# Two transformer layers on one core: the last expert item ahead of the next layer's first weight conversion, closing statistics on ScalarE, opening turns swapped

## The chip, the core and the metric

The kernel runs on one core of one Trainium2 chip. The core has TensorE (PE, matrix products and 128x128 turns), VectorE (DVE), ScalarE (ACT), GpSimd (POOL) and SyncE (SP), which here only issues DMAs. The metric is device time in microseconds (us), lower is better. The engines run their own instruction streams and wait for each other through semaphores.

## What is computed

Two layers of a hybrid backbone over 128 context tokens and 128 latent tokens (two "streams", s = 0 and 1), model width 1024. What matters of the reference, per layer:

```python
x <- LN(alpha*x + gate1 * MIX(mod1(x)))     # attention, Mamba scan and gMLP branches, from one projection w_in
x <- LN(alpha*x + gate2 * HMOE(mod2(x)))    # 4 groups x 8 experts, top 2 within one group

def layer_norm(x, g, b):
    mu = jnp.mean(xf, -1, keepdims=True)
    var = jnp.mean(jnp.square(xf - mu), -1, keepdims=True)
    y = (xf - mu) * lax.rsqrt(var + LN_EPS)
    return y * g + b
```

`mod1(x)` is `x * (1 + sc1) + sh1`, where shift and scale come from the conditioning vector times `w_ada`. The outputs are both streams after layer 1, and keys, values and scan states of each layer.

## The kernel before

**Program.** Each engine has one hand-ordered stream. Semaphores carry absolute counts. A plan (`make_plan`, from L141) gives each PSUM result a name and one of eight banks; `bank_full` waits until PE has filled it, `frees` hands it back.

**Opening of layer 0.** PE multiplies the conditioning with eight pieces of `w_ada` into bank 4. ScalarE copies the result out (`take_row`, L1553). PE then turns stream 0 of x (`turn_x`, eight 128x128 turns, which wait for the load of x), picks the modulation rows (`turn_mod`, L927), and runs six idle matmuls, `keep_busy` "busy2", whose result nobody reads. VectorE makes the modulation (L1893, L1943), ScalarE applies it (L1590) and rounds the result (L1597), and the q projection begins.

**Weights.** `w_in`, `w_branch` and `w_o` come in pieces of 1 MB into four raw slots. ScalarE copies a piece to fp32r (`wh`, the high part, L1568), VectorE subtracts it from the raw piece (`wl`, the low part, L1893), and both go through PE. `part_high` and `part_low` announce the parts; a raw slot can be loaded again once its low part is made. SyncE issues loads in order (L693).

**Expert items.** The channel mixer of a layer is 33 items (32 experts of 64 seats and one further tile). In an item PE multiplies with w1 and w3 (`up`, 32 matmuls of 128x256), adds the item before to the result banks (`scatter`), turns the hidden rows, and multiplies with w2 (`down`, eight matmuls of 128x512). ScalarE makes `sil` (L1838), `hidT` (L1840) and the high part `ygh` of the result (L1845); VectorE makes `hid` (L2645), the selections and the low part `ygl` (L1893). From item 28 on, the streams branch on whether more than one further tile is needed (`arms`): `one_more` is items 28 to 32, `few` those and six more. Each arm ends in a branch to the common code `done`.

**Seam of the layers.** In layer 0, ScalarE's `one_more` runs items 28 to 31, then `next_piece(0)` (the conversion of the first `w_in` piece of layer 1, which waits for its load), then item 32, then `next_piece(1)`. VectorE's runs item 32 and makes that piece's low part right behind `hid` of the item. Then come the residual (L1893 product with the gains, L2018 sum), row statistics (`sampled`, `spread`), ScalarE's root and scaling, and the turns of layer 1.

**Closing.** After item 32 of layer 1, VectorE makes product and sum of stream 0 (`x_last`), then of stream 1. ScalarE takes the statistics of stream 0 by sums of activations (L1875 to L1881); VectorE those of stream 1 by two L2022 instructions. ScalarE loads the table of the square root (L1631) and takes both roots. VectorE then finishes each stream: L2039 over the whole row, a reciprocal, and L2046 by halves, each half announced to SyncE, which stores it (L787).

Of the kernel before, what the change touches and what calls it, by code (L numbers as in the profile page):

```python
# [7 lines left out]
F32 = mybir.dt.float32  # L8
# [127 lines left out]
def make_plan(l):  # L136
# [23 lines left out]
    if l:  # L160
        plan.pop()
        plan.append(("busy1", 7))
# [157 lines left out]
def hybrid_backbone(nc, A, O):  # L320

    with ExitStack() as ctx:
# [314 lines left out]
        def arms(eng, who, l, waited, early, one_more, few):  # L637

            eng.wait_ge(need_ready, l + 1)
            eng.sem_inc(waited, 1)  # L640
            needed = eng.value_load(need[0:1, 0:1], min_val=0, max_val=1)
            one, two, done = [f"{who}_{l}_{name}" for name in ("one", "two", "done")]
            eng.br_cond(needed > 0, two, one).branch_hint(early)
            with nc.body(two, valid_engines=[eng.engine]):
                few()
                eng.br(done)
            with nc.body(one, valid_engines=[eng.engine]):
                one_more()
                eng.br(done)
            nc.switch_bb(done)  # L650
# [263 lines left out]
        def _(pe):  # L914
# [206 lines left out]
            for l in range(L):  # L1121
# [13 lines left out]
                if l == 0:  # L1135
                    turn_x(l, "x1T", (0,))
                    turn_mod(l, 0, "adaT0")
                    keep_busy(l, "busy2", 6)
                else:
                    keep_busy(l, "busy1", 10)  # L1140
                    turn_x(l, "x1T", (0,))
                    keep_busy(l, "busy2", 4)
# [399 lines left out]
        def _(act):  # L1542
# [31 lines left out]
            for l in range(L):  # L1574
# [259 lines left out]
                def items(run, first, end):  # L1834

                    for k in range(first, end):
                        act.wait_ge(up_done, run.items + k + 1)
                        A_(sil[:, :], bank[UP_BANK][:, 0:P], ACT.Silu).then_inc(sil_done, run.step(k, MAIN - 1))  # L1838
                        act.wait_ge(hid_turned, run.items + k + 1)
                        A_(hidT[:, :], bank[UP_BANK][:, 256:256 + P], ACT.Copy).then_inc(hidT_ready, run.step(k, MAIN - 1))  # L1840
                        if k + 1 < run.n:
                            take_seats(run, k + 1)
                            weigh(run, k + 1)
                        act.wait_ge(down_done, run.items + k + 1)
                        A_(ygh[:, :], bank[DOWN_BANK][:, :], ACT.Copy).then_inc(y_high, run.step(k, MAIN - 1))  # L1845
# [6 lines left out]
                def one_more():  # L1852
                    items(lasts[l], BRANCH_AT, MAIN - 1)
                    next_piece(0)
                    items(lasts[l], MAIN - 1, MAIN)
# [17 lines left out]
                else:  # L1873
                    act.wait_ge(x_last, 1)
                    A_(merged[:, 0, :], x[:, 0, :], ACT.Identity, accum_out=small[:, 0:1])  # L1875
                    act.drain().then_inc(row_sum, 1)
                    act.wait_ge(row_sum, 1)
                    A_(small[:, 1:2], small[:, 0:1], ACT.Copy, scale=-1.0 / D)
                    act.drain().then_inc(row_mean, 1)
                    act.wait_ge(row_mean, 1)  # L1880
                    A_(merged[:, 0, :], x[:, 0, :], ACT.Square, bias=small[:, 1:2], accum_out=small[:, 2:3])  # L1881
                    act.drain().then_inc(squares, 1)
                    square_root(4, l, slice(1, 2))
                    square_root(5, l, slice(0, 1))
# [3 lines left out]
        def _(dve):  # L1888
# [9 lines left out]
            V.memset(cT[:, :, :], 0.0)  # L1898
            drain()
# [68 lines left out]
            for l in range(L):  # L1968
# [37 lines left out]
                def residual(out, n):  # L2006
# [31 lines left out]
                    def finished(s, mean, shifted):  # L2038
                        V.scalar_tensor_tensor(out=x[:, s, :], in0=x[:, s, :], scalar=mean, in1=lnrow[:, 0, :], op0=shifted, op1=ALU.mult)  # L2039
                        drain()  # L2040
                        dve.wait_ge(root_done, 6 * l + 6 - s)
                        V.reciprocal(root[:, s:s + 1], root[:, s:s + 1])
                        drain()
                        for h in range(2):
                            hs = slice(h * 512, (h + 1) * 512)
                            V.scalar_tensor_tensor(out=x[:, s, hs], in0=x[:, s, hs], scalar=root[:, s:s + 1], in1=lnrow[:, 1, hs],  # L2046
# [3 lines left out]
                    if last:  # L2050
                        added(0).then_inc(x_last, 1)
                        product(1)
                        added(1)
                        sampled(1, 0)
                        sampled(1, 1)
                        spread(1)
                        dve.wait_ge(lnload, 2 * L * 16)
                        dve.wait_ge(squares, 1)
                        V.tensor_scalar(root[:, 0:1], small[:, 2:3], 1.0 / D, EPS, ALU.mult, ALU.add)
                        drain().then_inc(var_ready, 1)  # L2060
                        finished(0, small[:, 1:2], ALU.add)
                        finished(1, mean_var[:, 1, 0:1], ALU.subtract)
# [578 lines left out]
                def items(run, first, end, last_item=None):  # L2641

                    for k in range(first, end):
# [3 lines left out]
                        if last_item and k == end - 1:  # L2647
                            last_item()
# [4 lines left out]
                        if k + 2 < run.n:  # L2653
                            weigh(run, k + 2)
                        dve.wait_ge(y_high, run.items + k + 1)
# [18 lines left out]
                def next_piece():  # L2674
                    if l < L - 1:
                        cut[l + 1] = 0
                        convert_to(l + 1, 0)

                def one_more():
                    items(lasts[l], BRANCH_AT, MAIN, next_piece)  # L2680

                def few():
# [7 lines left out]
                    next_piece()  # L2690
# [54 lines left out]
```

## Time and profile before

| | us |
|---|---|
| three timed runs: lowest, median, highest | 1181.81, 1183.7, 1186.22 |
| the profiled execution's own time | 1179.19 |
| its span, first to last instruction | 1177.1 |
| PE busy | 1091.4 (93%) |
| DVE, ACT, POOL busy | 617.9 (52%), 455.7 (39%), 66.7 (6%) |
| mean granted TensorE clock, share of full | 0.977 |

The page gives busy time by engine and a chain of work that ended last. The timeline lists instructions in order of time: start, length, engine, line and operation, output<-input, count, and in brackets how long the engine stood idle before it and what released it. "issue" is waiting for nothing that the profile shows. L12 is line 12 of the kernel before.

### The profile page before, as it was taken

To read this page: it belongs to the slowest core of one execution; us is meant where nothing else is said; L and a number is where in the kernel's file an instruction comes from. 1 tells how busy PE (TensorE), PEld (TensorE's weight loads), DVE (VectorE), ACT (ScalarE), POOL (GpSimd) and SP (SyncE) were. 2 spreads that over 40 slices of the span, in tenths; PEclk is the share of its full clock that TensorE was granted. 3 is DMA by queue.
4 is the path that set the end of the run, shared out by engine and by line. 5 is a ranking of instruction groups with operands and counts; after the bars stand their busy time and mean duration, and the time that the engine had idled before them with its cause. 6 is when DMAs were issued, how large, how long until landed. Compare 5 with 4: busy or idle time off the path is not lost.

```text
span 1177.1 us, 18118 instructions
## 1 busy us (share of the span) xinstructions
PE 1091.4 (93%) x6869; PEld 762.6 (65%) x6869; DVE 617.9 (52%) x1218; ACT 455.7 (39%) x818; POOL 66.7 (6%) x113
## 2 busy tenths in 40 slices
PE   4999999999989999999879999999998999999993
PEld 0767778787766655555547777778776655555551
DVE  0654757788654442222267475678877344322224
ACT  0624455454343333333254344645523333333322
POOL 0400100100100000000002000010000000000000
PEclk8899999999999999999989999999999999999997
DMA  9997774554899999999939877446358799999991
GB/s 352 309 327 281 272 279 147 181 205 166 325 402 408 410 408 408 408 409 408 404 139 304 301 288 278 160 158 211 129 220 347 256 411 408 409 409 409 408 409 74
DMA packets 107981, 360.10 MB, mean 306 GB/s; under 512 B 9220, under 2 KB 12768, under 8 KB 99696
## 3 DMA queue, kind: packets, MB, share of 16 engines
q1 hardware_dynamic: 97392, 301.48, 67.2%
q0 software_dynamic: 10496, 57.39, 14.0%
q8 instruction: 57, 0.93, 0.3%
q14 instruction: 36, 0.29, 0.1%
HBM read 356.13 MB, written 3.74 MB: 306 GB/s over the span
## 4 chain that ended last, share of the span: by engine, by line
PE 61%; DVE 13%; DMA 9%; ACT 7%; issue 5%; DVEq 3%; SPq 1%; ACTq 1%
PE bank L927 58%; DMA raw<-in_w_in 4%; DVE wl L1893 3%; PE bank L930 3%; ACT wh L1568 3%; DMA first<-in_w_ada 2%; ACT hidT L1840 1%; DMA raw<-in_moe_w 1%; DMA adaw<-in_w_ada 1%; DVE merged L1893 1%; DVEq L2248 1%; SPq L715 1%; DVE tmp L1893 1%; DVE tmp L2232 1%; DVE seg L2372 1%
## 5 line engine op out<-in xcount | busy, mean ns | idle before, releaser
L1893 DVE TENSOR_TENSOR wl<-raw,wh 128x2048 fp32r<-128x2048 f32 (+1 forms) x76 | 169.1, 2236 | 61.3 <-ACT wh L1568 60.1
L1568 ACT ACTIVATE wh<-raw 128x2048 fp32r<-128x2048 f32 (+1 forms) x76 | 142.6, 1877 | 81.5 <-PE bank L927 41.9
L927 PE MATMUL bank<-wh,hTh 128*128 128x512 f32 x448 | 126.8, 403 | 1.4 <-ACT merged L1590 1.4
L927 PE MATMUL bank<-raw,xg 128*64 128x256 f32 x1088 | 124.7, 379 | 0.4 <-DMA raw<-in_moe_w 0.4
L927 PE MATMUL bank<-wh,hTl 128*128 128x512 f32 x448 | 122.4, 393 | 0.5 <-DVE hTl L1893 0.5
L927 PE MATMUL bank<-wl,hTh 128*128 128x512 f32 x448 | 121.5, 391 | 0.0
L927 PEld LDWEIGHTS bank<-raw,xg 128*64 128x64 f32 x1088 | 91.9, 137 | 39.9 <-issue 16.5
L927 PE MATMUL bank<-wide,xg 128*64 128x256 f32 x1024 | 117.3, 379 | 0.4 <-DMA wide<-in_moe_w 0.4
L2538 DVE TENSOR_SCALAR selT<-bank 128x256 fp32r<-128x256 f32 x66 | 28.0, 425 | 166.2 <-ACTq L1815 166.2
L927 PEld LDWEIGHTS bank<-wide,xg 128*64 128x64 f32 x1024 | 87.8, 137 | 37.2 <-issue 15.6
L927 PEld LDWEIGHTS bank<-wh,hTl 128*128 128x128 f32 x448 | 84.9, 190 | 19.5 <-DVE hTl L1893 0.9
L927 PEld LDWEIGHTS bank<-wl,hTh 128*128 128x128 f32 x448 | 84.6, 189 | 18.3
L927 PEld LDWEIGHTS bank<-wh,hTh 128*128 128x128 f32 x448 | 81.5, 190 | 19.0 <-issue 3.3
L2645 DVE SCALAR_TENSOR_TENSOR hid<-bank,gg,sil 128x128 f32<-128x128 f32 x66 | 23.2, 351 | 133.2 <-ACT sil L1838 132.8
L1838 ACT ACTIVATE sil<-bank 128x128 f32<-128x128 f32 x66 | 18.3, 277 | 183.8 <-PE bank L927 183.8
L927 PE MATMUL bank<-wide,hidT 128*64 128x512 f32 x272 | 67.6, 615 | 9.2 <-ACT hidT L1840 9.2
L927 PE MATMUL bank<-raw,hidT 128*64 128x512 f32 x256 | 62.0, 601 | 7.7 <-ACT hidT L1840 7.7
L927 PE MATMUL bank<-ygh,selT 64*128 64x512 f32 x264 | 59.5, 447 | 3.6 <-DVE ygl L1893 3.6
L1893 DVE TENSOR_TENSOR ygl<-bank,ygh 128x512 fp32r<-128x512 f32 x66 | 45.6, 691 | 28.0 <-ACT ygh L1845 28.0
L1845 ACT ACTIVATE ygh<-bank 128x512 fp32r<-128x512 f32 x66 | 39.4, 597 | 49.2 <-PE bank L927 49.2
L1808 ACT ACTIVATE xg<-room 128x256 f32 x132 | 48.1, 410 | 24.9 <-issue 24.9
L927 PE MATMUL bank<-ygl,selT 64*128 64x512 f32 x264 | 52.7, 395 | 0.0
(329 smaller groups left out, 1473.8 us busy)
## 6 DMA issues: line engine op xcount, KB each, us to landing
raw<-in_moe_w SPq DMA_DIRECT2D x136, 512.0 KB, 14.3
wide<-in_moe_w SPq DMA_DIRECT2D x128, 512.0 KB, 15.2
raw<-in_w_in SPq DMA_DIRECT2D x52, 1024.0 KB, 7.0
wide<-in_moe_w SPq DMA_DIRECT2D x34, 1024.0 KB, 16.6
adaw<-in_w_ada POOLq DMA_DIRECT2D x32, 1024.0 KB, 6.5
raw<-in_moe_w SPq DMA_DIRECT2D x32, 1024.0 KB, 16.5
raw<-in_w_branch SPq DMA_DIRECT2D x12, 1024.0 KB, 5.5
raw<-in_w_ada SPq DMA_DIRECT2D x8, 1024.0 KB, 9.9
```

Source lines behind the costliest of these rows:

```text
L715: sp.dma_start(dst[:, n * 1024:(n + 1) * 1024], src[:, h * 1024:(h + 1) * 1024]).then_inc(signal, 16)
L927: return behind(nc.tensor.matmul(*args, **kw))
L930: return behind(nc.tensor.transpose(*args))
L1568: A_(wh[c][:, 0:n], raw[:, r, 0:n], ACT.Copy).then_inc(part_high[c], 1)
L1808: ins = A_(xg[k % 2][:, 4 * h:4 * h + 4, :], room[h][:, :, bass.ds(at, SEATS)], ACT.Copy)
L1838: A_(sil[:, :], bank[UP_BANK][:, 0:P], ACT.Silu).then_inc(sil_done, run.step(k, MAIN - 1))
L1840: A_(hidT[:, :], bank[UP_BANK][:, 256:256 + P], ACT.Copy).then_inc(hidT_ready, run.step(k, MAIN - 1))
L1845: A_(ygh[:, :], bank[DOWN_BANK][:, :], ACT.Copy).then_inc(y_high, run.step(k, MAIN - 1))
L1893: return V.tensor_tensor(o, a, b, op)
L2232: return V.scalar_tensor_tensor(out=out, in0=gates_[:, s, hs], scalar=1.0, in1=t[:, :], op0=ALU.add, op1=ALU.mult)
L2538: V.tensor_scalar(selT[k % 2][:, :, :], bank[SELECT_BANK][:, 0:256].rearrange("p (s t) -> p s t", s=2), 0.0, None, ALU.is_gt).then_inc(sel ...
L2645: V.scalar_tensor_tensor(out=hid[:, :], in0=bank[UP_BANK][:, P:2 * P], scalar=gg[:, k % 2:k % 2 + 1], in1=sil[:, :], op0=ALU.mult, op1=ALU ...
```

## The change

Four edits, in the order of the program.

1. Opening of layer 0: PE first runs six idle matmuls "busy1", then `turn_mod`, then `turn_x` of stream 0, then "busy2" as before.
2. The branches at the end of both arms, on PE, ScalarE and VectorE, get a hint instruction at the head of the arm.
3. Seam: ScalarE's item 32 is no longer behind `next_piece(0)`; the conversion comes within item 32, behind `hidT` and ahead of `ygh`. VectorE makes the low part by halves: the first ahead of `ygl` of item 32, the second behind it.
4. Closing: ScalarE loads the table of the square root ahead of all, by a square root whose result is not used, and takes sum, mean, squares and root of both streams. VectorE no longer samples stream 1 and finishes both streams through `tmp`, in order.

```diff
@@ make_plan
-        plan.append(("busy1", 7))
+    plan.append(("busy1", 7))
@@ arms
             with nc.body(two, valid_engines=[eng.engine]):
+                back = eng.mark_branch_hint_location()
                 few()
-                eng.br(done)
+                eng.br(done).branch_hint(back)
             with nc.body(one, valid_engines=[eng.engine]):
+                back = eng.mark_branch_hint_location()
                 one_more()
-                eng.br(done)
+                eng.br(done).branch_hint(back)
@@ tensor
                 if l == 0:
+                    keep_busy(l, "busy1", 6)
+                    turn_mod(l, 0, "adaT0")
                     turn_x(l, "x1T", (0,))
-                    turn_mod(l, 0, "adaT0")
                     keep_busy(l, "busy2", 6)
@@ scalar
                             take_seats(run, k + 1)
                             weigh(run, k + 1)
+                        if last_item and k == end - 1:
+                            last_item()
                         act.wait_ge(down_done, run.items + k + 1)
                         A_(ygh[:, :], bank[DOWN_BANK][:, :], ACT.Copy).then_inc(y_high, run.step(k, MAIN - 1))
...
                 def one_more():
-                    items(lasts[l], BRANCH_AT, MAIN - 1)
-                    next_piece(0)
-                    items(lasts[l], MAIN - 1, MAIN)
+                    items(lasts[l], BRANCH_AT, MAIN, lambda: next_piece(0))
                     next_piece(1)
...
-                    act.wait_ge(x_last, 1)
...
-                    square_root(4, l, slice(1, 2))
-                    square_root(5, l, slice(0, 1))
+                    A_(small[:, 6:7], C["iota"][:, 0:1], ACT.Sqrt)
+                    for s in range(2):
+                        at = 3 * s
+                        act.wait_ge(x_last, s + 1)
+                        A_(merged[:, s, :], x[:, s, :], ACT.Identity, accum_out=small[:, at:at + 1])
+                        act.drain().then_inc(row_sum, 1)
+                        act.wait_ge(row_sum, s + 1)
+                        A_(small[:, at + 1:at + 2], small[:, at:at + 1], ACT.Copy, scale=-1.0 / D)
+                        act.drain().then_inc(row_mean, 1)
+                        act.wait_ge(row_mean, s + 1)
+                        A_(merged[:, s, :], x[:, s, :], ACT.Square, bias=small[:, at + 1:at + 2], accum_out=small[:, at + 2:at + 3])
+                        act.drain().then_inc(squares, 1)
+                        act.wait_ge(squares, s + 1)
+                        A_(root[:, s:s + 1], small[:, at + 2:at + 3], ACT.Sqrt, scale=1.0 / D, bias=small[:, 7:8]).then_inc(root_done, 1)
@@ vector
+            V.memset(small[:, 7:8], EPS)
...
-                    def finished(s, mean, shifted):
-                        V.scalar_tensor_tensor(out=x[:, s, :], in0=x[:, s, :], scalar=mean, in1=lnrow[:, 0, :], op0=shifted, op1=ALU.mult)
+                    def finished(s):
+                        dve.wait_ge(row_mean, s + 1)
+                        V.scalar_tensor_tensor(out=tmp[:, :], in0=x[:, s, :], scalar=small[:, 3 * s + 1:3 * s + 2], in1=lnrow[:, 0, :],
+                                               op0=ALU.add, op1=ALU.mult)
...
-                        added(1)
-                        sampled(1, 0)
-                        sampled(1, 1)
-                        spread(1)
+                        added(1).then_inc(x_last, 1)
                         dve.wait_ge(lnload, 2 * L * 16)
-                        dve.wait_ge(squares, 1)
-                        V.tensor_scalar(root[:, 0:1], small[:, 2:3], 1.0 / D, EPS, ALU.mult, ALU.add)
-                        drain().then_inc(var_ready, 1)
-                        finished(0, small[:, 1:2], ALU.add)
-                        finished(1, mean_var[:, 1, 0:1], ALU.subtract)
+                        finished(0)
+                        drain()
+                        finished(1)
...
-                        if last_item and k == end - 1:
-                            last_item()
...
+                        if last_item and k == end - 1:
+                            last_item(0)
                         dve.wait_ge(y_high, run.items + k + 1)
...
-                def next_piece():
+                def next_piece(half):
                     if l < L - 1:
-                        cut[l + 1] = 0
-                        convert_to(l + 1, 0)
+                        r, hs = RAW_AT[l + 1][0] % SLOTS, slice(half * PIECE // 2, (half + 1) * PIECE // 2)
+                        dve.wait_ge(part_high[0], N_PART[0].mixer(l + 1, 1))
+                        dve.wait_ge(*main.finished(LOW_SLOT[0]))
+                        done = tt(wl[0][:, hs], raw[:, r, hs], wh[0][:, hs].bitcast(F32), ALU.subtract)
+                        if half:
+                            done.then_inc(part_low[0], 1)
 
                 def one_more():
                     items(lasts[l], BRANCH_AT, MAIN, next_piece)
+                    next_piece(1)
```

## Rows read from the trace of the kernel before

**Rows 1.** The page: the chain that ended last, share of the span.
```profile
PE 61%; DVE 13%; DMA 9%; ACT 7%; issue 5%; DVEq 3%; SPq 1%; ACTq 1%
```

**Rows 2.** Timeline of the opening: start, length, instruction, [idle before it <- releaser].
```profile
31.02 1.94 PE L930 MATMUL bank<-cst,x 128*128 128x128 f32 x8 [2.10 <-issue]
32.76 1.71 PE L927 MATMUL bank<-cst,ada_row 128*128 128x8 f32 x8
...
34.32 2.72 PE L927 MATMUL bank<-cst 128*128 128x512 bf16 x6
34.58 0.21 DVE L1893 TENSOR_TENSOR mod<-bank,bada 128x32 f32<-128x32 f32 x1 [31.07 <-PE bank L927]
...
35.36 0.81 ACT L1590 ACTIVATE merged<-bank,mod 128x128 f32<-128x128 f32 x2 [3.25 <-DVEq L1952]
...
37.49 2.04 PE L927 MATMUL bank<-wh,hTh 128*128 128x512 f32 x4 [0.45 <-ACT merged L1590]
```

**Rows 3.** DMA view: issue, size, us from issue to landing.
```profile
x<-in_x_prompt SPq DMA_DIRECT2D x1, 512.0 KB, 21.5
```

**Rows 4.** Windows: stretch, length, busy of PE, PEld, DVE, ACT, POOL, PEclk, DMA share, GB/s.
```profile
38.00:40.00 2.00, 2.00 (x6) 1.55 (x5) 0.69 (x3) 2.00 (x3) 1.23 (x2) 0.53 1.12 328
...
52.00:54.00 2.00, 2.00 (x11) 1.65 (x10) 1.91 (x5) 0.91 (x1) 2.00 (x4) 1.00 0.44 147
```

**Rows 5.** Chain of the opening: start, us, what.
```profile
57.54 17.40 DMA raw<-in_w_in
```

**Rows 6.** Timeline of layer 0's last item, item 32.
```profile
587.73 1.91 ACT L1568 ACTIVATE wh<-raw 128x2048 fp32r<-128x2048 f32 x1 [5.68 <-DMA raw<-in_w_in]
589.54 0.26 ACT L1838 ACTIVATE sil<-bank 128x128 f32<-128x128 f32 x1
...
590.17 2.28 DVE L1893 TENSOR_TENSOR wl<-raw,wh 128x2048 fp32r<-128x2048 f32 x1
...
591.30 3.68 PE L927 MATMUL bank<-wide,hidT 128*64 128x512 f32 x8 [0.52 <-ACT hidT L1840]
...
595.78 0.69 DVE L1893 TENSOR_TENSOR ygl<-bank,ygh 128x512 fp32r<-128x512 f32 x1 [3.33 <-ACT ygh L1845]
...
597.91 1.29 DVE L1893 TENSOR_TENSOR tmp<-bank,g2rows 128x512 f32<-128x512 f32 x2 [1.44 <-PE bank L927]
```

**Rows 7.** Timeline of item 31, and the end of item 32's first product.
```profile
577.67 0.28 ACT L1838 ACTIVATE sil<-bank 128x128 f32<-128x128 f32 x1 [2.86 <-PE bank L927]
...
579.48 1.94 PE L927 MATMUL bank<-raw,hidT 128*64 128x512 f32 x8 [0.24 <-ACT hidT L1840]
...
581.45 0.60 ACT L1845 ACTIVATE ygh<-bank 128x512 fp32r<-128x512 f32 x1 [0.68 <-PE bank L927]
...
583.63 1.24 PE L927 MATMUL bank<-raw,xg 128*64 128x256 f32 x9
```

**Rows 8.** Timeline of the closing, after item 32 of layer 1.
```profile
1158.93 1.29 DVE L1893 TENSOR_TENSOR tmp<-bank,g2rows 128x512 f32<-128x512 f32 x2 [0.95 <-PE bank L927]
1160.32 1.23 DVE L2018 SCALAR_TENSOR_TENSOR x<-x,tmp 128x1024 f32<-128x1024 f32 x1
1161.61 1.06 ACT L1875 ACTIVATE merged<-x 128x1024 f32<-128x1024 f32 x1 [4.42 <-DVEq L2019]
...
1164.49 1.28 ACT L1631 ACT_TABLE_LOAD   x1
1167.22 0.69 DVE L2022 BATCH_NORM_STATS2 stats<-x 128x6 f32<-128x512 f32 x1 [2.18 <-issue]
...
1168.67 1.29 DVE L2039 SCALAR_TENSOR_TENSOR x<-x,small,lnrow 128x1024 f32<-128x1024 f32 x1
...
1171.61 1.28 DVE L2039 SCALAR_TENSOR_TENSOR x<-x,mean_var,lnrow 128x1024 f32<-128x1024 f32 x1
...
1173.19 1.41 DVE L2046 SCALAR_TENSOR_TENSOR x<-x,root,lnrow 128x512 f32<-128x512 f32 x2
```

**Rows 9.** DMA view of 1164 to 1169 us: queue, packets, MB, share.
```profile
q14 instruction: 2, 0.02, 1.3%
```

More of the change, by code:

```diff
@@ L1832, in begin, with items @@
                     weigh(run, 0)
-                def items(run, first, end):
+                def items(run, first, end, last_item=None):
                     for k in range(first, end):
@@ L1873, in _ @@
                 else:
-                    act.wait_ge(x_last, 1)
[L1875 to L1882, printed above, removed]
-                    square_root(4, l, slice(1, 2))
-                    square_root(5, l, slice(0, 1))
+                    A_(small[:, 6:7], C["iota"][:, 0:1], ACT.Sqrt)
[12 more added lines that the diff above has]
+                        A_(root[:, s:s + 1], small[:, at + 2:at + 3], ACT.Sqrt, scale=1.0 / D, bias=small[:, 7:8]).then_inc(root_done, 1)
         @block.vector
@@ L2036, in scaled @@
                         return V.tensor_scalar(x[:, s, :], x[:, s, :], mean_var[:, s, 0:1], root[:, s:s + 1], ALU.subtract, ALU.mult)
-                    def finished(s, mean, shifted):
-                        V.scalar_tensor_tensor(out=x[:, s, :], in0=x[:, s, :], scalar=mean, in1=lnrow[:, 0, :], op0=shifted, op1=ALU.mult)
+                    def finished(s):
+                        dve.wait_ge(row_mean, s + 1)
+                        V.scalar_tensor_tensor(out=tmp[:, :], in0=x[:, s, :], scalar=small[:, 3 * s + 1:3 * s + 2], in1=lnrow[:, 0, :],
+                                               op0=ALU.add, op1=ALU.mult)
                         drain()
-                        dve.wait_ge(root_done, 6 * l + 6 - s)
+                        dve.wait_ge(root_done, 6 * l + 5 + s)
                         V.reciprocal(root[:, s:s + 1], root[:, s:s + 1])
@@ L2045, in finished @@
                             hs = slice(h * 512, (h + 1) * 512)
-                            V.scalar_tensor_tensor(out=x[:, s, hs], in0=x[:, s, hs], scalar=root[:, s:s + 1], in1=lnrow[:, 1, hs],
+                            V.scalar_tensor_tensor(out=x[:, s, hs], in0=tmp[:, hs], scalar=root[:, s:s + 1], in1=lnrow[:, 1, hs],
                                                    op0=ALU.mult, op1=ALU.add).then_inc(out_ready, 1)
@@ L2689, in few @@
                     items(run, 0, MORE)
-                    next_piece()
+                    next_piece(0)
+                    next_piece(1)
                 run = mains[l]
```

## The prediction, made before the kernel was changed

> **What bounds the kernel now.** I read the page first. Its chain of what ended last is 61% TensorE, 13% VectorE, 9% DMA and 7% ScalarE [rows 1]: a chain through many hands, so each edit is judged at its own place. Three places are touched, and each is read in the timeline by the idle time in brackets and who ended it.
>
> *Opening.* PE stands 2.10 us before the turns of x [rows 2]. The load of x was issued at 9.38 and took 21.5 us [rows 3], so it lands at 30.9: the turns could not start sooner. Behind them wait the eight small matmuls of the modulation. VectorE gets them at 34.58, ScalarE starts at 35.36, PE's q projection at 37.49 after 0.45 us of idleness [rows 2].
>
> *Seam.* ScalarE stood 5.68 us for the load of layer 1's first weight piece and converted it from 587.73. Only then came `sil` of item 32, at 589.54 [rows 6], although PE had ended that item's first product at 583.63 + 1.24 = 584.87 [rows 7]. The last item is held up by a conversion that it does not need. TensorE, idle meanwhile, came back slow: eight down matmuls took 3.68 us [rows 6] against 1.94 in item 31 [rows 7]. The residual starts at 597.91 [rows 6].
>
> *Closing.* After the last scatter VectorE alone carries the end: products, sums, statistics, two finishes. In the middle the second statistics instruction waits 2.18 us for nothing that the profile shows [rows 8]. In that stretch the only DMA traffic is two instruction packets [rows 9], so I read it as VectorE waiting for its own code.
>
> **Part 1, the opening (0.7 us gained; bounds 0.2 lost to 2.5 gained).** In the new order PE ends its conditioning matmuls at 31.02 - 2.10 = 28.9 and runs busy1 at once (six matmuls, 2.72 us by the row of busy2 [rows 2]), so to 31.7. The modulation matmuls need ScalarE's copy of a 128x512 result (0.60 us for one of that size [rows 7], so it is over before busy1 is) and take some 1.6 us of the 1.71 in their row: ready at 33.3, for 34.5 now. So modulation is 1.2 us earlier. ScalarE needs the first four turned blocks as well, at 33.3 + half of 1.94 = 34.3, so it starts 1.1 us earlier than 35.36. PE itself: turns to 35.2, busy2 to 37.9 at the present slow rate, 0.4 later than 37.49. This is the price of the edit: 2.7 us of idle matmuls where 2.1 us were free. It is repaid only by a faster clock. [...] Q's first four matmuls took 2.04 [rows 2], and PE ran six in 38 to 40 [rows 4] where it could run twelve: with the clock up by 37 this gives back 1.5, and PE is 1.1 earlier at about 42, as ScalarE is. At worst the clock rises as before and 0.2 us is lost; at best busy1 itself ends fast and modulation gains over 2. What of this survives? ScalarE later waits for a piece issued at 57.54 that needs 17.40 us [rows 5], among GpSimd's loads, which this edit doesn't move. The DMAs have free room just before, 52 to 54 with a share of 0.44 [rows 4], so an earlier issue is partly used. I carry on 0.7 of 1.1.
>
> The clock in this stretch: the rows show only that it rose after 8.9 us of nearly unbroken work from 31.02, the first part of it turns [rows 2, 4]. [...]
>
> **Part 2, the seam (5.0 us; bounds 2.5 and 5.4).** In item 31 `sil` starts at 577.67 and the down product at 579.48, 1.81 later, for 1.94 [rows 7]. Item 32 starts at 584.91: down product 586.72 to 588.66. The conversion of the piece still starts at 587.73, since its load lands as before, and ends at 589.64. Now `ygh` waits behind it on ScalarE (in item 31 it started as the product ended [rows 7]): 589.67 to 590.27, a new wait of 1.0 us. On VectorE, `ygl` stands behind the first half of the low part. That starts at 589.67 and takes 2.28 / 2 = 1.14 [rows 6], so `ygl` runs 590.85 to 591.55. PE scatters; the residual can start 0.95 us later at full clock (as in the closing [rows 8]) or 1.44 at half [rows 6]: 592.5 to 593.0. The second half fills this gap, 591.6 to 592.8. Residual at 592.9: 597.91 - 592.9 = 5.0 us.
>
> PE idles from 588.66 to 591.7, 3.0 us, so its clock may fall again. Its next work is the scatter and ten idle matmuls. If the clock is still low at the turns of layer 1 (1.94 us for eight at half clock [rows 2]) and at q's first matmuls, up to 2.5 us go. The upper bound is 5.4, with full clock and a second half that costs nothing. Queued behind moved steps: the second conversion comes behind `ygh` as before and its load follows the first; the root's table load (1.28 [rows 8]) follows it, beside the residual's products and sums. SyncE's next load waits for the whole low part, 592.8 against 592.45, beside work that is 5 us earlier; the three other slots were asked for before. Layer 1 loads behind this point are released by computation, so they move along, also those whose rate ends layer 1's items.
>
> **Part 3, the closing (2.7 us; bounds 1.2 and 4.3).** VectorE loses two statistics instructions, aggregation, two small ones and the 2.18 us. Its new sequence: products and sums as now, ending 1160.32 + 1.23, + 1.29, + 1.23 and three short gaps = 1164.35. A finish takes 1171.61 - 1168.67 = 2.94, the last one to 1173.19 + 1.41 = 1174.60, so 2.99 [rows 8]. With a drain between: 1164.35 + 2.94 + 0.1 + 2.99 = 1170.4, 4.2 less than 1174.60. ScalarE must keep up. Per stream it needs 1164.49 - 1161.61 = 2.88 [rows 8] and a root of 0.2: stream 0 done at 1164.7, stream 1's mean 1.5 later at 1166.2, its root at 1167.8. VectorE asks for them at 1167.4 and 1168.8, so about 1 us of cover each. The table load (1.28 [rows 8]) moves into ScalarE's 4.4 us of idleness.
>
> Where does the code wait go? It belongs to a place in the instruction stream, not to the statistics. Counting the diff, VectorE has nine more instructions ahead of the closing: a memset, two hints a layer, and the second half with its wait in both arms of layer 0. So the wait meets the ninth instruction ahead of where it was, which is the drain behind the first two products. VectorE asks there at 1158.95; from asking to running took 1167.22 - 1164.35 = 2.87, so the first sum starts at 1161.8 instead of 1160.32 [rows 8]: 1.5 us late. 4.2 - 1.5 = 2.7. If the hints or luck remove it, 4.2; if it falls behind the products or on ScalarE, down to 1.2.
>
> [...]
>
> **Sum.** 0.7 + 5.0 + 2.7 = 8.4 us. The profiled execution took 1179.19 (span 1177.1), so 1170.8. The median of the runs shown is 4.5 above it, at 1183.7: 1183.7 - 8.4 = 1175.3.
>
> **Rivals.**
> - *The code wait is gone* or lands in idleness. [...] 0.7 + 5.0 + 4.2 = 9.9, so 1173.8.
> - *The opening gives nothing*: the clock rises as before, or the DMA of [rows 5] lands unmoved. 5.0 + 2.7 = 7.7, so 1176.0. [...]
> - *The seam gives half*: low clock over the first q matmuls, or one code wait of 2.2 to 2.9 us right after the arms of layer 0, where VectorE and ScalarE work in turns. 8.4 - 4 = 4.4, so 1179.3.
> [...]
> - *It doesn't do what it says*: were `few` the arm taken, part 2 would be nothing, 1180.3. The conversion ahead of `sil` [rows 6] is the order of `one_more`, so nearly excluded.
>
> **How the numbers follow.** Forecast 0.50, code wait gone 0.16, opening nothing 0.12, seam half 0.18, slower 0.03, no effect 0.01. A measurement of this kernel tells 0.5% or 5.9 us from no change. The first three are past that, and a little of the fourth: faster 0.80, same 0.17, slower 0.03. The range reaches from the best of the opening with no code wait (about 12, and 2 for the spread of medians) to half a seam and a little more: 1170 to 1180.5.
>
> **What would show each step.** Opening: the modulation on VectorE near 33.3, q near 37.5, granted clock full before 38. Seam: `sil` of item 32 within 0.1 us of its product, down matmuls at 1.94, `ygh` right behind the conversion, residual 5 us earlier relative to `sil` of item 31. Closing: no statistics on VectorE, and an "issue" wait of about 1.5 us ahead of the first sum; 2.9 us per finish. I am wrong if PE's clock stays low through layer 1's turns, if ScalarE's statistics come after VectorE asks, or if new "issue" waits stand behind the arms.

## The result and the profile after

| | kernel before | changed kernel |
|---|---|---|
| median of four runs (lowest, highest) | 1184.62 (1181.81, 1186.22) | 1173.65 (1171.44, 1176.59) |
| ratio, 95% interval | | 0.9923 [0.9901, 0.9945] |
| the profiled execution (its span) | 1179.19 (1177.1) | 1176.59 (1174.7) |

The changed kernel is 9.1 us faster (0.77% of 1184.6; 6.5 to 11.7), where 8.4 had been forecast. The time alone doesn't choose between the forecast and its nearest rivals (9.9 without the wait for code, 7.7 without the opening); the traces have to. The two profiled executions differ by 2.6 us only: the one of before is faster than any of its four timed ones, the one of after is the slowest of its four. So the pair is read place by place here, and where the difference of 9 went in it is a question of its own. One of the 12 timed executions of `e2_seam` below, in the slow state, took 6061 us and is left out of its ratio.

Line numbers below are those of the kernel that ran, so they move by a few: L929 and L932 on PE are L927 and L930 of before, L1899 on VectorE is L1893.

The page of the changed kernel answers [rows 1]: span and the chain by engine.

```profile
span 1174.7 us, 18149 instructions
...
PE 61%; DVE 12%; DMA 11%; ACT 6%; issue 4%; DVEq 3%; ACTq 1%; SPq 1%; POOL 0%; POOLq 0%
```

The same hands, with VectorE a little less and DMA a little more in it.

**Opening**, the timeline that answers [rows 2], and a two-microsecond window of it (columns as in [rows 4]):

```profile
28.86 2.16 PE L929 MATMUL bank<-cst 128*128 128x512 bf16 x6
30.86 0.95 PE L929 MATMUL bank<-cst,ada_row 128*128 128x8 f32 x8
31.67 1.12 PE L932 MATMUL bank<-cst,x 128*128 128x128 f32 x8
31.92 0.22 DVE L1899 TENSOR_TENSOR mod<-bank,bada 128x32 f32<-128x32 f32 x1 [27.87 <-PE bank L929]
32.48 0.81 ACT L1593 ACTIVATE merged<-bank,mod 128x128 f32<-128x128 f32 x2 [0.36 <-DVEq L1959]
34.62 1.17 PE L929 MATMUL bank<-wh,hTh 128*128 128x512 f32 x4 [0.54 <-ACT merged L1593]
...
30.00:32.00 2.00, 2.00 (x15) 1.58 (x14) 0.08 (x1) 1.83 (x2) 0.00 (x0) 0.93 1.01 399
```

The granted clock is 0.93 of full over 30 to 32, where before it was 0.53 over 38 to 40 [rows 4]. (Its records in all 14 profiled executions show 1.00 and 0.50 alone, full and half clock below; here it was half from 20.1 to 30.3, before from 22.8 to 39.9.) So the modulation's matmuls take 0.95 us for 1.71 and the turns 1.12 for 1.94 [rows 2], busy1 takes 2.16 where busy2 took 2.72, and q starts 2.9 us earlier.

**Seam**, layer 0's item 32, answering [rows 6]:

```profile
585.18 0.28 ACT L1841 ACTIVATE sil<-bank 128x128 f32<-128x128 f32 x1 [2.92 <-PE bank L929]
586.98 1.94 PE L929 MATMUL bank<-wide,hidT 128*64 128x512 f32 x8 [0.52 <-ACT hidT L1843]
588.90 1.91 ACT L1571 ACTIVATE wh<-raw 128x2048 fp32r<-128x2048 f32 x1 [2.06 <-DMA raw<-in_w_in]
590.71 0.58 ACT L1850 ACTIVATE ygh<-bank 128x512 fp32r<-128x512 f32 x1
590.84 1.23 DVE L1899 TENSOR_TENSOR wl<-raw,wh 128x1024 fp32r<-128x1024 f32 x1 [4.93 <-ACT wh L1571]
591.98 0.68 DVE L1899 TENSOR_TENSOR ygl<-bank,ygh 128x512 fp32r<-128x512 f32 x1
592.58 1.22 DVE L1899 TENSOR_TENSOR wl<-raw,wh 128x1024 fp32r<-128x1024 f32 x1
593.71 1.28 DVE L1899 TENSOR_TENSOR tmp<-bank,g2rows 128x512 f32<-128x512 f32 x2
...
600.22 1.97 PE L932 MATMUL bank<-cst,x 128*128 128x128 f32 x8 [2.34 <-ACTq L1643]
```

`sil` follows its product at once, the down matmuls take 1.94 as in item 31 [rows 7], and the wait left is ScalarE's 2.06 us for the load. The residual's product starts 4.2 us earlier than in [rows 6], 4.4 counted from `sil` of item 31.

**Closing**, answering [rows 8]:

```profile
1157.51 0.69 DVE L1899 TENSOR_TENSOR ygl<-bank,ygh 128x512 fp32r<-128x512 f32 x1 [3.79 <-ACT ygh L1850]
1160.55 1.29 DVE L1899 TENSOR_TENSOR tmp<-bank,g2rows 128x512 f32<-128x512 f32 x2 [2.34 <-issue]
1163.22 1.06 ACT L1881 ACTIVATE merged<-x 128x1024 f32<-128x1024 f32 x1 [4.30 <-DVEq L2026]
1166.10 1.28 DVE L2047 SCALAR_TENSOR_TENSOR tmp<-x,small,lnrow 128x1024 f32<-128x1024 f32 x1 [0.20 <-issue]
1169.20 0.29 ACT L1890 ACTIVATE root<-small 128x1 f32<-128x1 f32 x1
1169.22 1.28 DVE L2047 SCALAR_TENSOR_TENSOR tmp<-x,small,lnrow 128x1024 f32<-128x1024 f32 x1
1170.81 1.42 DVE L2055 SCALAR_TENSOR_TENSOR x<-tmp,root,lnrow 128x512 f32<-128x512 f32 x2
```

The statistics are gone from VectorE, and each finish takes 3.0, with 0.1 to the next. The wait that I read as one for code is there again, now ahead of the first product (two instruction packets in 1157 to 1161): 2.34, of which 0.95 would have been spent on the scatter anyway [rows 8]. ScalarE's second root ends at 1169.49, a microsecond before it is asked for.

### The profile page after: what moved, and what is told of

The parts are those of the page before. It is cut to its first block, busy times and chain, and to the rows that moved or that the text cites. A ratio compares the mean times of both kernels' runs of the same rounds, so it can differ in the third digit from the quotient of the medians.

```text
span 1174.7 us, 18149 instructions
## 1 busy us (share of the span) xinstructions
PE 1094.7 (93%) x6875; PEld 765.9 (65%) x6875; DVE 616.4 (52%) x1215; ACT 458.6 (39%) x824; POOL 66.9 (6%) x113
## 4 chain that ended last, share of the span: by engine, by line
PE 61%; DVE 12%; DMA 11%; ACT 6%; issue 4%; DVEq 3%; ACTq 1%; SPq 1%; POOL 0%; POOLq 0%
PE bank L929 58%; DMA raw<-in_w_in 5%; PE bank L932 3%; DVE wl L1899 3%; DMA wide<-in_moe_w 3%; ACT wh L1571 3%; DMA adaw<-in_w_ada 3%; ACT hidT L1843 1%; DVE merged L1899 1%; DVEq L2252 1%; DVE seg L2376 1%; DVE tmp L1899 1%; DVE tmp L2236 1%; DMA decay<-decay_rows 1%; DVE xbc L2171 0%
## 5 line engine op out<-in xcount | busy, mean ns | idle before, releaser
L1899 DVE TENSOR_TENSOR wl<-raw,wh 128x2048 fp32r<-128x2048 f32 (+2 forms) x77 | 169.3, 2209 | 69.1 <-ACT wh L1571 67.5
L929 PE MATMUL bank<-wh,hTh 128*128 128x512 f32 x448 | 127.3, 404 | 1.1 <-ACT hTh L1600 0.6
L929 PE MATMUL bank<-raw,xg 128*64 128x256 f32 x1088 | 124.6, 379 | 0.2 <-DMA raw<-in_moe_w 0.2
L929 PE MATMUL bank<-wh,hTl 128*128 128x512 f32 x448 | 123.1, 395 | 0.5 <-DVE hTl L1899 0.5
L929 PE MATMUL bank<-wl,hTh 128*128 128x512 f32 x448 | 122.2, 393 | 0.0
L929 PEld LDWEIGHTS bank<-raw,xg 128*64 128x64 f32 x1088 | 92.3, 137 | 39.2 <-issue 16.2
L929 PE MATMUL bank<-wide,xg 128*64 128x256 f32 x1024 | 117.3, 379 | 0.4 <-DMA wide<-in_moe_w 0.4
L929 PEld LDWEIGHTS bank<-wide,xg 128*64 128x64 f32 x1024 | 87.8, 137 | 37.2 <-issue 15.6
L929 PEld LDWEIGHTS bank<-wh,hTl 128*128 128x128 f32 x448 | 85.1, 190 | 19.6 <-DVE hTl L1899 1.1
L929 PEld LDWEIGHTS bank<-wl,hTh 128*128 128x128 f32 x448 | 85.2, 190 | 18.4
L929 PEld LDWEIGHTS bank<-wh,hTh 128*128 128x128 f32 x448 | 82.0, 191 | 19.1 <-issue 3.4
L929 PE MATMUL bank<-wide,hidT 128*64 128x512 f32 x272 | 65.9, 601 | 9.2 <-ACT hidT L1843 8.6
L929 PE MATMUL bank<-raw,hidT 128*64 128x512 f32 x256 | 62.0, 601 | 7.7 <-ACT hidT L1843 7.7
L929 PE MATMUL bank<-ygh,selT 64*128 64x512 f32 x264 | 59.1, 443 | 5.5 <-DVE ygl L1899 5.5
L1899 DVE TENSOR_TENSOR ygl<-bank,ygh 128x512 fp32r<-128x512 f32 x66 | 45.6, 692 | 24.0 <-ACT ygh L1850 23.8
L929 PE MATMUL bank<-ygl,selT 64*128 64x512 f32 x264 | 52.7, 393 | 0.0
```

The source lines that it names most:

```text
L929: return behind(nc.tensor.matmul(*args, **kw))
L1899: return V.tensor_tensor(o, a, b, op)
```

## The experiments

Twelve runs in three sets. Intervals are 95% ones of the ratio to the kernel before; its median was 1183.6 in the first set (`e`, 32 executions) and 1183.4 in the third (`r`, 28). The second set (`o`, `s`) has one execution of each kernel, for the trace only: 1182.3 before, 1180.0, 1181.2, 1172.4 and 1172.9 for `o1`, `o2`, `o3` and `s1`. Instruction places on VectorE are told as "n ahead", the number of instructions that stand ahead of the closing more than in the kernel before.

**Each part alone.** `e1_open` is the kernel before with this edit only:

```
     if l:
         plan.pop()
-        plan.append(("busy1", 7))
+    plan.append(("busy1", 7))
...
                 if l == 0:
+                    keep_busy(l, "busy1", 6)
+                    turn_mod(l, 0, "adaT0")
                     turn_x(l, "x1T", (0,))
-                    turn_mod(l, 0, "adaT0")
```

> The kernel before with the opening's change alone. In the profiled pair the first q matmul came 2.9 us earlier and the lead held until 150 us, then fell to nothing. Theory A (the lead of the opening lasts in most executions; what took it in the profiled one was a stretch of half clock at 133 to 139 us and a load of adaw that came late for it, which strike now here and now there): 2 to 3 us faster than before. Theory B (the lead always ends at the loads of adaw that GpSimd issues, as in the prediction's rival): 0 to 0.7 us faster. The profile should show the q projection near 34.6 in both.

Ratio 0.9997 [0.998, 1.0014]: 0.4 us faster, between 2.4 faster and 1.7 slower. q started at 34.44. The number is what theory B expected, with theory A's 2 to 3 at the edge of the interval; B's mechanism falls below.

`e2_seam` has only the seam's edits (`last_item` in both engines, the low part by halves), without hints:

> The kernel before with the seam's change alone, without branch hints. Theory A (the lead of 4.4 us read at the residual's product lasts into the end): 4.4 us faster. Theory B (layer 1's mixer takes it back at the loads of adaw and of the decay rows, 0.8 us were left of all at its first item in the profiled pair): 0 to 1 us faster. Closing as before, with its wait of 2.2 us for code at another instruction, since the second half adds two instructions to VectorE's stream in each arm.

Ratio 0.9947 [0.9927, 0.9966]: 6.3 us faster (4.0 to 8.6). Theory A; B is out. About 0.4 of it is the closing's: `ygl` to the end took 16.9 us for 17.3 before, since the wait for code moved there too.

`e3_close` has only the closing's edits:

> The kernel before with the closing's change alone. Nothing of the end can be taken back by anything, so the theories agree: from the profiled pair, ygl to the end took 3.2 us less (2.3 with the residual's later start counted), so 2.4 to 3.3 us faster. If the wait for code is a matter of the place in the stream, one added instruction ahead of the closing leaves it one instruction earlier than before (counted from the first product, at the drain or instruction behind the second product or sum), and it costs 2.2 to 2.9 us there; if it belongs to the statistics instructions, it is gone and the gain is 4 us or more.

Ratio 0.9986 [0.9967, 1.0006]: 1.7 us faster, between 3.9 faster and 0.7 slower. `ygl` to the end took 16.0 us for 17.3 before, so 1.3, under what I expected, because all of the wait is exposed there. `e4_nohints` is the changed kernel less this, in both arms:

```
-                back = eng.mark_branch_hint_location()
-                eng.br(done).branch_hint(back)
+                eng.br(done)
```

> The changed kernel without the two branch hints per arm. If the hints do nothing but add instructions: the same within 0.3 us but for the wait for code, which moves from the first closing product to a place four or so instructions later (two hints a layer fewer), at the first sum or the second product, and costs 2.2 to 2.9 us there in place of 1.6: up to 1 us slower than the changed kernel, so 8 to 9 us faster than before. If the hints are what spares waits behind the arms: waits ended by nothing of 2.2 to 2.9 us each stand behind the arms of both layers, and it is 3 to 8 us slower than the changed kernel.

Ratio 0.994 [0.9917, 0.9963], 7.1 us faster (4.4 to 9.8): nothing that the timing can tell from the changed kernel. On VectorE no wait ended by nothing stands behind the arms of layer 0 (588 to 612 us), with or without hints. In the closing the hints only move the wait, from the second product (2.10) to the first (2.34). Here are the waits of `e2_seam`, `e3_close` and `e4_nohints` in VectorE's timelines:

```profile
1164.07 1.23 DVE L2018 SCALAR_TENSOR_TENSOR x<-x,tmp 128x1024 f32<-128x1024 f32 x1 [1.63 <-issue]
```

```profile
1162.92 1.23 DVE L2022 SCALAR_TENSOR_TENSOR x<-x,tmp 128x1024 f32<-128x1024 f32 x1
1167.02 1.28 DVE L2044 SCALAR_TENSOR_TENSOR tmp<-x,small,lnrow 128x1024 f32<-128x1024 f32 x1 [2.87 <-ACTq L1882]
```

```profile
1161.31 0.69 DVE L1897 TENSOR_TENSOR tmp<-bank,g2rows 128x512 f32<-128x512 f32 x1
1164.11 0.69 DVE L1897 TENSOR_TENSOR tmp<-bank,g2rows 128x512 f32<-128x512 f32 x1 [2.10 <-issue]
```

The one of `e3_close` is put down to ScalarE's mean, but that was there by 1163, 4 us earlier. Counted in instructions the six kernels agree, not-taken arms included: 0 ahead, second statistics (before, 2.18 us, and `e1_open`, 2.10); 1 ahead, the wait in front of the first finish (`e3_close`, 2.87); 4, the drain ahead of the second sum (`e2_seam`, 1.63); 5, the second half of the second product (`e4_nohints`, 2.10); 11 (the changed kernel, 2.34), the first product. That is each time the same instruction number of VectorE's program, to within one: in the changed kernel the semaphore instruction ahead of the product already waits (its record is at 1160.48). The branch out of the arm isn't the cause. The traces of before and of `e4_nohints` have no record of a branch there, the changed kernel's has one (at 1157.54), and all three wait.

**Opening taken apart.** `o1_busy_only` and `o2_swap_only` are the kernel before with one of the two edits:

```
o1_busy_only:
+    plan.append(("busy1", 7))
...
+                    keep_busy(l, "busy1", 6)
                     turn_x(l, "x1T", (0,))
                     turn_mod(l, 0, "adaT0")
o2_swap_only:
+                    turn_mod(l, 0, "adaT0")
                     turn_x(l, "x1T", (0,))
-                    turn_mod(l, 0, "adaT0")
```

> The kernel before with six idle matmuls (busy1) ahead of the first turns and the turns still ahead of the modulation's matmuls. Read in the trace only: the end of the first stretch of half clock, and q's first matmul. Theory C (what brings the clock up early is that PE has no idle stretch behind the conditioning matmuls): full clock from about 30 to 32, as with the whole opening, in place of 38 to 40. The turns then start near 31 and take 1.1 us for eight, the modulation's matmuls follow near 32.2, 0.5 later than in the changed kernel, VectorE's modulation starts near 32.5 and q near 35.2. Theory D (the order brings it): clock up near 38 to 40, q at 37.5 or later.

> The kernel before with the modulation's matmuls ahead of the turns and no busy1. Theory C: the idle stretch of 2 us stays, so the clock stays at half until 38 to 40; modulation 0.3 to 1 us earlier than before (near 33.6 to 34.3), q near 37.0 to 37.9. Theory D: clock up near 30 to 32 and q near 34.6.

A window of the first, then two lines of the second's timeline:

```profile
32.00:34.00 2.00, 2.00 (x18) 1.64 (x18) 0.34 (x2) 0.13 (x1) 1.14 (x2) 1.00 1.06 390
```

```profile
30.02 1.03 PE L927 MATMUL bank<-cst,ada_row 128*128 128x8 f32 x8 [1.25 <-issue]
...
34.18 1.83 PE L927 MATMUL bank<-wh,hTh 128*128 128x512 f32 x4
```

With busy1 alone the clock is up from 31.8 on, as theory C said, but q starts only at 36.24, 1.0 later than expected. With the swap alone q starts at 34.18, earlier than in any kernel with busy1. Against my numbers (37.0 to 37.9): the modulation's matmuls no longer stand behind turns that wait for the load of x, and start at 30.02 for 32.76 before. How the lead divides between this and the clock, and how much busy1 is worth beside the swap, this one execution can't say: in it the clock happened to be full from 28.5 to 31.9, over the modulation and the turns, and half again until 35.3. Theory C's condition, that an idle stretch keeps the clock at half, did not hold in it.

`o3_busy_turns` has 11 turns in place of busy1's matmuls:

> The changed kernel with busy1 of layer 0 made of 11 turns of the identity (2.7 us at half clock by eight turns in 1.94) in place of six idle matmuls. [...] If turns of this kind count like matmuls: full clock from 30 to 32 and q at 34.6 to 35.

Half clock until 36.2, q at 36.49, not the 34.6 to 35 expected if the turns count like matmuls. But `r1_after` below, the changed kernel itself with its matmuls, had half clock until 36.6 and q at 36.83 in its profiled execution. So this can't tell turns from matmuls, and it stays open.

**Order at the seam.** `s1_low_whole` makes both halves ahead of `ygl`:

```
-                            last_item(0)
+                            last_item(0), last_item(1)
...
                     items(lasts[l], BRANCH_AT, MAIN, next_piece)
-                    next_piece(1)
```

> The changed kernel with both halves of the low part ahead of ygl at layer 0's last item (same instructions, other order). Read in the trace only, from the first conversion of layer 1 on (588.9 in the changed kernel's profile): in the changed kernel ygl starts 3.1 after it and the residual's product 4.8 after it. Theory (VectorE's order sets this, as the prediction's part 2 has it): ygl 1.2 later, at 4.3, and the product at 4.3 + 0.7 + 0.95 = 5.9 to 6.1, so 1.1 to 1.3 later. Rival (the clock of TensorE sets it): the product later by under 0.5.

```profile
586.86 1.91 ACT L1571 ACTIVATE wh<-raw 128x2048 fp32r<-128x2048 f32 x1 [1.12 <-DMA raw<-in_w_in]
...
591.07 0.68 DVE L1899 TENSOR_TENSOR ygl<-bank,ygh 128x512 fp32r<-128x512 f32 x1
...
593.20 1.29 DVE L1899 TENSOR_TENSOR tmp<-bank,g2rows 128x512 f32<-128x512 f32 x2 [1.44 <-PE bank L929]
```

From the conversion `ygl` comes at 4.2 (3.1 in the changed kernel) and the product at 6.3 (4.8): 1.5 us, 1.1 of it VectorE's order and 0.4 a slower scatter. The theory holds, and the order with the split is worth about 1.1.

**The whole again, the opening undone, the wait moved.** `r1_after` is the changed kernel, `r2_no_open` the same without the opening's edit. `r3_pad` adds five drains at the start of VectorE's program, so the closing stands 16 ahead:

```
             V.memset(small[:, 7:8], EPS)
-            drain()
+            for _ in range(6):
+                drain()
```

`r4_pad_busy` has them too, and ahead of layer 0's last scatter:

```
+                    if l == 0:
+                        masks = cst[:, P:3 * P].bitcast(BF16)
+                        for _ in range(12):
+                            mm(bank[UP_BANK][:, :], masks[:, 0:P], masks[:, 0:512], start=True, stop=True, skip_group_check=True)
                     scatter(main, MAIN - 1, True)
```

> The changed kernel once more, as the yardstick of this set: 8.5 to 10 us faster than before, as at first (ratio 0.9923), and the sum of the three parts alone (0.4 + 6.3 + 1.7 = 8.4 us). Its closing should again show 2.3 us ended by nothing ahead of the first product, since the instructions stand at the same places.

> The changed kernel with the opening's edit undone. Theory B (the opening's 2.9 us are lost again before layer 0's first item: the opening alone gave 0.4 us): within 1 us of the changed kernel. Theory A (they last, and the measurement of the opening alone missed them): 2 to 3 us slower than the changed kernel. VectorE's stream has the same length, so the closing is the same as in the changed kernel.

> The changed kernel with five more drains at the start of VectorE's program, 11 + 5 = 16 instructions ahead of the closing more than before. Five instructions ahead of the first product stands the wait for ygh, in which VectorE stands 3.8 us anyway. Theory (the wait belongs to the 1886th instruction of VectorE's stream, whatever it is): it goes into that stand, the first product starts 1.64 us behind the start of ygl in place of 3.04, 1.4 us earlier, and the kernel is 1.4 us faster than the changed one. Rival (the branch behind ygl makes VectorE fetch what follows in any case): the product still waits over 2 us, no gain.

> As the kernel with the five drains, and with 12 idle matmuls between the last down product and the last scatter of layer 0, so that TensorE doesn't stand for 3.9 us there. Theory (the low clock at the seam comes from this stand): no half clock from 589 to 603, the turns of layer 1 take 1.2 in place of 1.97 us, q's first matmul comes 0.5 to 1 us earlier behind the residual's product, and the kernel is 2 to 2.5 us faster than the changed one. Rival (the clock falls for the stands behind, while the residual is summed): still half clock somewhere from 589 to 604, no gain from the matmuls, or up to 0.3 us lost where they run past ygl.

| | ratio | 95% |
|---|---|---|
| `r1_after` | 0.9936 | 0.9912 to 0.9961 |
| `r2_no_open` | 0.9944 | 0.9926 to 0.9962 |
| `r3_pad` | 0.9975 | 0.9955 to 0.9995 |
| `r4_pad_busy` | 0.996 | 0.9942 to 0.9978 |

`r1_after` is 7.6 us faster than before (4.6 to 10.4), a little under the 8.5 to 10 expected; its wait stands ahead of the first product again. `r3_pad` should have been 1.4 us faster than `r1_after` and was 4.6 slower, though the two intervals just overlap. Its timeline, at the start of layer 1, on VectorE in the last item and the closing, and on PE:

```profile
604.87 0.21 DVE L2034 BATCH_NORM_AGGREGATE mean_var<-stats 128x2 f32<-128x12 f32 x1
607.75 0.15 DVE L2036 TENSOR_SCALAR root<-mean_var 128x1 f32<-128x1 f32 x1 [2.67 <-issue]
...
1157.24 0.35 DVE L2650 SCALAR_TENSOR_TENSOR hid<-bank,gg,sil 128x128 f32<-128x128 f32 x1 [5.42 <-issue]
...
1164.41 1.29 DVE L1899 TENSOR_TENSOR tmp<-bank,g2rows 128x512 f32<-128x512 f32 x2 [0.96 <-PE bank L929]
```

```profile
609.28 1.16 PE L932 MATMUL bank<-cst,x 128*128 128x128 f32 x8 [1.48 <-DVE x L2044]
...
1158.49 3.47 PE L929 MATMUL bank<-wide,hidT 128*64 128x512 f32 x8 [0.52 <-ACT hidT L1843]
```

The first product does follow the scatter at once (0.96 for 2.34 idle), the 1.4 us are there, and the rival is out. But the wait went to `hid`, one instruction ahead of the place I had counted: 5.42 for the usual 2.9 to 3.0, 2.5 more, in the middle of the item's chain. PE, idle for it, ran the down product at half clock (3.47 for 1.94: 1.5). And another wait of 2.67 appeared at the start of layer 1. In the changed kernel the same instruction number comes five instructions later in the work, around a subtraction of 2.28 us, and nothing waits there. PE stood 1.48 for it ahead of the turns of stream 1, so at least 1.5 of it count. With all of it 2.5 + 1.5 + 2.7 - 1.4 = 5.3, with 1.5 of it 4.1, against 4.6 measured. The same two waits (2.70 and 5.41) stand in `r4_pad_busy`.

In `r4_pad_busy` the clock stayed full to 598, over the scatter, where the changed kernel's was not. The windows 589 to 598 and 598 to 604, of `r4_pad_busy` and of the changed kernel:

```profile
589.00:598.00 9.00, 4.80 (x24) 2.04 (x22) 8.23 (x15) 4.76 (x5) 0.00 (x0) 1.00 0.75 275
598.00:604.00 6.00, 5.95 (x23) 4.20 (x24) 3.58 (x6) 2.33 (x6) 0.00 (x0) 0.72 0.00 1
```

```profile
589.00:598.00 9.00, 5.07 (x18) 2.03 (x18) 6.88 (x9) 5.49 (x4) 0.00 (x0) 0.81 0.90 322
598.00:604.00 6.00, 3.78 (x14) 2.54 (x15) 4.67 (x10) 3.78 (x8) 0.00 (x0) 0.72 0.03 11
```

From the residual's product to q it took 9.45 us, 9.86 in the changed kernel, 9.46 in `r1_after` without such matmuls. The rival holds: the clock falls behind the scatter as well, and from the product on there are 0.4 us to be won at most. Ahead of it the full clock spared 0.2 to 0.4: from the conversion to the product it took 4.8, where `r1_after` and `e2_seam`, with half clock over the scatter, took 5.1 and 5.2. The kernel was expected 2 to 2.5 us faster than the changed one and was 2.8 slower than `r1_after`, as the two waits of the five drains would have it; it was 1.8 faster than `r3_pad`, within the noise.

## Where the gain went in the profiled pair

All 14 profiled executions have the same work between the first q matmul and the first `sil` of layer 0. Beside it stands how long the granted clock was half (0.50) from 41 us to that `sil`.

| half clock, us | q to first `sil`, us | executions (q start) |
|---|---|---|
| 3.4 | 315.97, 316.01, 316.08 | before (37.5), `o1` (36.2), `e3` (36.9) |
| 6.8 | 316.89, 317.15, 317.20 | `r4` (35.4), `r1` (36.8), `s1` (35.4) |
| 10.2 | 319.04, 319.27, 319.56, 319.70, 319.72 | after (34.6), `e2` (37.5), `e4` (35.5), `e1` (34.4), `o3` (36.5) |
| 13.7 | 320.15, 321.85 | `r3` (36.3), `o2` (34.2) |
| 20.5 | 323.80 | `r2` (37.3) |

Each microsecond at half clock goes with about half a microsecond more (7.8 us for 17.1). When q started plays little part: a fit gives 0.1 us lost of each us that it starts earlier, and at most 0.4. So no load takes the opening's lead in this stretch: theory B's mechanism and the prediction's [rows 5] fall. The load of [rows 5] itself shows it, in the changed kernel's chain:

```profile
52.24 2.21 DVE wl L1899
...
54.47 17.46 DMA raw<-in_w_in
```

It is issued when VectorE's low part is done, 3.1 us earlier than at 57.54, takes as long as before, and so lands 3.0 earlier. In the changed kernel's profiled execution the lead of 2.8 us ended at one of these stretches. Its windows:

```profile
132.00:134.00 2.00, 1.61 (x10) 1.41 (x9) 1.58 (x5) 0.00 (x0) 0.00 (x0) 0.67 0.87 307
134.00:136.00 2.00, 2.00 (x8) 1.58 (x7) 1.73 (x4) 0.00 (x0) 0.00 (x0) 0.50 0.98 345
136.00:138.00 2.00, 2.00 (x6) 1.53 (x5) 1.93 (x2) 0.00 (x0) 0.00 (x0) 0.50 0.86 326
```

From 134 on PE is fully busy in them at half clock; four matmuls of `wh` with `hTh` take 2.07 there, and 1.20 in the kernel before. Layer 1's mixer did the same to the seam's lead: 4.7 us at 714, 2.6 behind a stretch of half clock at 699 to 706, 0.7 behind a load of decay rows at 796 that VectorE stood 2.6 us for, and behind another stretch at 908 it was 0.8 us later than before. Which execution gets which stretch differs for one and the same kernel: up to the first `sil`, the changed kernel's had them from 132.7 (6.8 us) and 337.5 (3.4), `r1_after`'s from 77.5 and 330.1 (3.4 each). In the timed runs, time and mean granted clock go together: for the 32 runs of before in the first set the correlation is -0.63, some 0.9 us for each 0.001 of clock (-0.54 and 0.6 for the 28 of the third set). No run changed the clock alone. That the clock costs the time is read in layer 0's mixer from the table and from these matmuls at half speed; for the rest it is the likely reading, not shown.

## Why the prediction was right, point by point

| us gained | predicted | read at its place | timed alone |
|---|---|---|---|
| opening | 0.7 (1.1 at about 42) | 1.8 at q (2.9 in the pair) | 0.4 (-1.7 to 2.4) |
| seam | 5.0 | 4.7 | 6.3 (4.0 to 8.6) |
| closing | 2.7 | 2.6 | not in this form |
| sum | 8.4 | 9.1 | 9.1 (6.5 to 11.7), the whole |

The column in the middle is from means of profiled executions, except the closing: q at 35.50 with the whole opening (7: after, `r1`, `r3`, `r4`, `s1`, `e1`, `e4`), 37.29 without (4); `sil` of item 31 to q of layer 1, 24.76 with the new seam as it is (6: after, `r1`, `r2`, `e2`, `e4`, `o3`), 29.50 without (5); `ygl` to the end, 17.32 and 14.72 in the pair. That this column adds up to the measured 9.1 to the tenth is luck, with an interval of 2.6 on either side; `r1_after` gave 7.6.

- *Opening.* Too small by half at its place, in the step that priced PE at the present slow rate until 37 and so kept q at 37.5. In the pair busy1 took 2.16 and not 2.72, the modulation 0.95 and not 1.6, VectorE was ready at 31.92 and not 33.3, and q started at 34.62. In `r1_after` the clock stayed half until 36.6 and the forecast fits: VectorE 33.40 for 33.3, ScalarE 34.33 for 34.3, and q at 36.83. The clock rose between 29.9 and 36.6 in the seven executions, for 37.8 to 39.9 in the four. No run shows the term 1.1 as it was made up, from a clock up by 37 since PE stands idle less: that was my estimate, and `o2_swap_only`, which keeps 1.25 us of that idle stretch, had full clock from 28.5 to 31.9 and again from 35.3. The cut from 1.1 to 0.7 for [rows 5] was wrong: it took that load to be one that the edit doesn't move, and it moved by the whole lead. Both errors made the forecast too small; that 0.7 lies near the timed 0.4 and 0.9 says little, with 2 us of noise on each. Whether all 1.8 survive, timing can't say: undoing the opening cost 0.9 us (0.9944 against 0.9936), inside either interval.
- *Seam.* The chain was right in every link, `ygh` behind the conversion and the halves around `ygl` included. The size hangs on when the load lands: 588.90 in the profiled execution for 587.73, and with it the product at 593.71 for 592.9. The halves took 1.23, not 1.14, and PE idled 3.9 us ahead of the scatter, not 3.0. The low clock at the turns (1.97 for 1.16) cost 0.4 of the 2.5 allowed.
- *Closing.* The size is right, for a partly wrong place. I counted nine instructions and the drain behind the products; there are eleven, and the wait meets the first product. The hints add six, not four: with a hint the branch out of the second arm is kept in each layer (records at 591.5 and 1157.5), which has no record in the traces without hints. At the product the scatter hides 0.95 of the wait, so 1.4 is left for the forecast 1.5. That the two places cost about the same is luck. ScalarE kept up, with a microsecond of cover as said.
- *Rivals.* "The code wait is gone": no. "The opening gives nothing": not at its place, though the timing can't exclude it. "Slower", with its 0.03: no wait ended by nothing stands on VectorE behind the arms of layer 0 in the changed kernel, but `r3_pad` has one there of 2.67 us and one of 2.5 in the last item, for five instructions more. "Seam gives half": no, the clock did fall twice there, for 0.4. "It doesn't do what it says": no, the new order stands in the timeline.
- *From profile to median.* 4.5 us were added because the profiled execution of before lies below its median. That was right: the one of after lies 2.9 above its own, and the pair alone would have shown 2.6. The median forecast, 1175.3, is 1.6 above the measured one: 0.7 from the gain, and 0.9 because the kernel before came out at 1184.6 where 1183.7 was known.

## What to carry to other kernels

Read a change at its own place in several profiled executions: `ygl` to the end took 14.5 to 14.7 us in the five profiled ones with the changed kernel's closing at its place, while whole runs of one kernel differ by 12 (1177.19 to 1189.21 for before). Where the clock has a hand in it, as in the opening, several are needed even so. A conversion or load of the next stage belongs behind the last work that doesn't need it; that was half of the gain (4.7 of 9.1 us). And the waits of the closing that nothing in the profile ends (1.6 to 2.9 us) kept to an instruction number of VectorE, to within one, in six kernels: where a trace shows such a wait, count where an edit moves it before adding even a drain. With five drains more, `r3_pad` had waits of 2.5 and 2.67 us that the changed kernel has not.

## What the runs showed of the hardware that was not expected

- Standing at a semaphore didn't spare VectorE the wait for code. In `r3_pad` it stood 2.9 us for `sil` of the last item, until 1154.7, and the wait of 2.5 us came behind that; the one instruction packet in the window 1151 to 1157 started at 1155.7. Waits that nothing ends were 1.6 to 2.9 us on VectorE where exposed, and those of the closing at the same instruction number in each kernel, to within one. That they are waits for code is read from such packets; no run changed the fetching itself.
- The first long stretch of full clock came at times 7 us apart (29.9 to 36.6) in seven executions with the same opening, q with it (34.4 to 36.8). One trace can't price an edit that works by the clock.
- A stretch of half clock went with about half its length more time (0.48 us for each us) even in a mixer where PE waits for ScalarE, VectorE and loads in turn.
